# Cached outputs of a decoder step: transposes for the fold, an earlier place for the new keys' products, a later one for the next head's first far keys

**Profiler page.** How to read it: one execution, slowest core, us unless ns; L and a number is a source line. 1 busy time by engine, 2 the same in 40 slices (tenths; PEclk the granted TensorE clock), 3 DMA queues, 4 the chain that set the end, 5 groups by cost and what they waited for, 6 DMA issues and landing times.

```text
span 2359.6 us, 43881 instructions
## 1 busy us (share of the span) xinstructions
PE 2285.6 (97%) x17409; PEld 2239.8 (95%) x17409; DVE 1599.9 (68%) x2107; ACT 910.5 (39%) x1320; POOL 255.2 (11%) x458
## 2 busy tenths in 40 slices
PE   7999999999999999999998999999999989999997
PEld 7999999999999999999997899999889989999996
DVE  7667877777777777778755767766676756553435
ACT  5444444444444444444432343334333432332221
POOL 0100000000000000000012222222222110001000
PEclk9999999999999999999999999999999999999998
DMA  5443433344343333434357678768766574334333
GB/s 173 132 132 110 125 116 112 112 123 124 110 126 110 118 113 120 121 113 146 117 157 240 208 232 246 223 192 244 241 199 195 187 231 121 122 122 130 107 103 114
DMA packets 400521, 357.94 MB, mean 152 GB/s; under 512 B 15851, under 2 KB 360043, under 8 KB 398667
## 3 DMA queue, kind: packets, MB, share of 16 engines
q1 hardware_dynamic: 363168, 206.28, 29.9%
q0 software_dynamic: 37168, 148.95, 19.7%
HBM read 308.75 MB, written 46.41 MB: 151 GB/s over the span
## 4 chain that ended last, share of the span: by engine, by line
PE 87%; DMA 5%; DVE 5%; issue 2%; ACT 1%; SPq 0%; DVEq 0%; ACTq 0%
PE acc L746 48%; PE acc L818 29%; DMA raw<-in_w_in 2%; PE scp L904 2%; PE turn L890 1%; DMA cache<-in_cache_v 1%; PE scp L878 1%; PE turn L842 1%; DMA raw<-in_w_o_b 1%; PE acc L798 1%; PE turn L755 1%; DVE prod L1572 1%; PE scp L914 1%; DVE far L1573 1%; DMA xs<-in_x_t 1%
## 5 line engine op out<-in xcount | busy, mean ns | idle before, releaser
L746 PE MATMUL acc<-xh,wph 128*128 128x288 f32 x2856 | 849.9, 298 | 7.8 <-issue 7.1
L746 PE MATMUL acc<-xl,wph 128*128 128x288 f32 x2856 | 842.6, 295 | 0.0
L746 PE MATMUL acc<-xh,wpl 128*128 128x288 f32 x2856 | 839.7, 294 | 0.0
L746 PEld LDWEIGHTS acc<-xh,wph 128*128 128x128 f32 x2856 | 535.2, 187 | 9.6 <-issue 8.5
L746 PEld LDWEIGHTS acc<-xh,wpl 128*128 128x128 f32 x2856 | 537.8, 188 | 0.0
L746 PEld LDWEIGHTS acc<-xl,wph 128*128 128x128 f32 x2856 | 536.3, 188 | 0.0
L1368 DVE TENSOR_TENSOR wl<-raw,wh 128x512 fp32r<-128x512 f32 x256 | 176.5, 690 | 341.4 <-ACT wh L1048 341.1
L1048 ACT ACTIVATE wh<-raw 128x512 fp32r<-128x512 f32 x256 | 161.0, 629 | 520.4 <-PE acc L818 448.8
L818 PE MATMUL acc<-xh,wh 128*128 128x288 f32 x1024 | 239.6, 316 | 7.3 <-DVE wl L1368 7.3
L818 PE MATMUL acc<-xl,wh 128*128 128x288 f32 x1024 | 224.6, 301 | 0.0
L818 PE MATMUL acc<-xh,wl 128*128 128x288 f32 x1024 | 224.6, 301 | 0.0
(11 more groups left out here) (233 smaller groups left out, 3601.3 us busy)
## 6 DMA issues: line engine op xcount, KB each, us to landing
raw<-in_w_in SPq DMA_DIRECT2D x128, 256.0 KB, 5.5
cache<-in_cache_v POOLq DMA_DIRECT2D x64, 448.0 KB, 5.3
w_a<-in_w_in SPq DMA_DIRECT2D x52, 512.0 KB, 3.8
w_c<-in_w_in SPq DMA_DIRECT2D x52, 512.0 KB, 3.8
w_b<-in_w_in SPq DMA_DIRECT2D x52, 512.0 KB, 3.9
w_d<-in_w_in SPq DMA_DIRECT2D x52, 512.0 KB, 4.2
ones<-in_ones_k POOLq DMA_DIRECT2D x64, 256.0 KB, 4.0
raw<-in_w_out SPq DMA_DIRECT2D x64, 256.0 KB, 2.7
```

Of the source, the lines that this page charges most:

```text
L746: done = pe.matmul(bank, w[ring][:, k, :], a[x][:, k, :], start=(j in (0, 1, 3, 5) and k == 0 and t == 0), stop=(k == HK - 1 and t == 2), ...
```

**Old kernel.**

- Time of 3 runs: 2363.94 us median (2356.49 to 2372.04)
- Span of the profiled execution: 2359.6 us
- TensorE matmul (PE) busy: 2285.6 us (97%)
- VectorE (DVE) busy: 1599.9 us (68%)
- ScalarE (ACT) busy: 910.5 us (39%)
- GpSimd (POOL) busy: 255.2 us (11%)
- Mean granted TensorE clock: 0.986

**Reference program.**

```python
def dilated_attn_sample(q, k_new, v_new, k_cache, v_cache, window, dil):
    T, dh = q.shape[1], q.shape[-1]
    band = window // dil
    Wc = k_cache.shape[1]
    k_all = jnp.concatenate([k_cache, k_new], axis=1)
    v_all = jnp.concatenate([v_cache, v_new], axis=1)
    idx = Wc + jnp.arange(T)[:, None] - dil * jnp.arange(band + 1)[None, :]
    ...
    s = jnp.einsum('bthe,btjhe->bthj', q, kg) * (dh ** -0.5)
    ...
    o = jnp.einsum('bthj,btjhe->bthe', p, vg) / den[..., None]
```

**Patch.**

- `sample_out` turns each 16x128 block of `osm` with a transpose, to 128x16. VectorE then adds the two halves of 8 columns with a reduction over them (`halves_at`). The matrix `fold` is gone.
- The products of the new tokens' values with their probabilities leave `sample_out` and become `new_out`, at step 34. They go to another place in PSUM, `new_at`, in the second bank of `turn`.
- `far_ones` for the next head's b = 0 moves from step 28 to step 30.

```diff
-SLOT_ONES = [28, 38, 0, 2, 5, 9, 14, 18]
+SLOT_ONES = [30, 38, 0, 2, 5, 9, 14, 18]
...
+SLOT_NEW = 34
...
-        fold = sb("fold", [2 * DEC_T, DEC_T], base + 1184 - 32)
...
+        new_at = turn[:, 1, 3 * P:3 * P + SAMP]
+        halves_at = scp[:, 0:2 * SAMP].rearrange("p (b w t) -> p b t w", b=DEC_B, w=2)
...
+                def new_out():
+
+                    pe.wait_ge(turn_read, turn_no(f, ("pts", 1)))
+                    for g in range(GROUPS):
+                        pe.matmul(new_at, vN[par][g][0:SAMP, 4, :], psn[0:SAMP, g, :],
+                                  start=(g == 0), stop=(g == GROUPS - 1))
+
                 def sample_out():
                     bank_free("sample_out")
-                    for g in range(GROUPS):
-                        pe.matmul(scp[:, SEQ:SEQ + SAMP], vN[par][g][0:SAMP, 4, :], psn[0:SAMP, g, :],
-                                  start=(g == 0), stop=(g == GROUPS - 1))
                     for b in range(DEC_B):
-                        done = pe.matmul(scp[:, DEC_T * b:DEC_T * (b + 1)], osm[:, b * P:(b + 1) * P], fold[:],
-                                         start=True, stop=True)
+                        done = pe.transpose(scp[:, 2 * DEC_T * b:2 * DEC_T * (b + 1)], osm[:, b * P:(b + 1) * P],
+                                            ident[0:2 * DEC_T, 0:2 * DEC_T])
                     done.then_inc(scored, 1)
...
+                        if s == SLOT_NEW:
+                            new_out()
...
-                                v.tensor_tensor(fold[:], ident[0:2 * DEC_T, 0:DEC_T], ident[0:2 * DEC_T, DEC_T:2 * DEC_T],
-                                                ALU.add).then_inc(zeroed, 1)
...
-                            links.then(v.tensor_copy(otmp[:], scp[:, SEQ:SEQ + SAMP]))
-                            v.tensor_tensor(otmp[:], otmp[:], scp[:, 0:SAMP], ALU.add).then_inc(score_read, 1)
+                            links.then(v.tensor_reduce(otmp[:].rearrange("p (b t) -> p b t", b=DEC_B), halves_at,
+                                                       mybir.AxisListType.X, ALU.add))
+                            v.tensor_tensor(otmp[:], otmp[:], new_at, ALU.add).then_inc(score_read, 1)
```

**Outcome.** New time over old: 0.990, so faster.

The changed kernel took 2336.95 us (median of 4 runs, 2335.47 to 2339.6) against 2361.49 us of the kernel before in 4 runs. The ratio is 0.990, with a 95% interval of 0.988 to 0.992: 24.5 us less.

A forecast was written before the change was run, and what follows sets the result against it. The prediction took TensorE, busy 97% of the span, and its waits to bound the kernel. Savings of 9 us (fold), 4.5 us (wait, half kept) and 1 us (filling) sum to 14.5 us, giving 2350 us, range 2336 to 2363.

The forecast's parts named there:

- No term for the granted clock: Behind step 39: the forecast counted TensorE's passes and waits only, and gave its clock no size.
- The passes of the fold, 9 us: Fold of cached outputs: eight single-record transposes replace 16 passes per head, 1.1 us less per head, 9 us in all.
- The new keys' products cost the same at step 34 and fill about 1 us of waits: Moved from step 39, they may fill part of TensorE's 5.8 us of waits for low value parts; 1 us counted.
- The wait for the split of the probabilities goes, 9 us: Far keys move from step 28 to 30, which should remove TensorE's seven waits, 9.0 us, 1.3 us at most.
- Half of the gain, 4.5 us, comes back: Behind step 30: the far keys' 2.43 us on VectorE stand ahead of the third low value part, returning 4.5 us.
- the clock: Behind step 39: most of the gain is eight 1.2 GHz stretches going, 12 to 14 us; no chance given.
- the wait at step 30: Far keys' move: the wait is the larger part of the gain, 9 us or more, clock no part; no chance given.

**Why the prediction was right in direction and too small.**

Main cause of the measured 24.5 us: TensorE makes fewer passes at the end of each head's frame and no longer waits for the split of the probabilities into high and low parts, and, what the forecast had no term for, its clock no longer falls behind step 39. In the traces (23.3 us apart) these are 10.7 us for the passes, 10.2 us for the wait, of which 4.7 came back just behind it, and 5.0 us in the stretch behind step 39. With the step-39 edits alone (transposes, and new keys' products moved) the kernel was 11.5 us faster than before; with the far keys' move alone it was 10.1 us faster, and putting that move back in the changed kernel cost 11.0 us. The forecast had 10 and 4.5 us for them, 14.5 us in all; 2336.95 us is at the edge of its 2336 to 2363, and 24.5 us are just over the 1% within which it put a chance of 0.85. Step by step, by the traces over all eight heads:

- *No term for the granted clock.* This step failed: the forecast added up passes and waits and put at nothing, without a reason, what the clock takes behind step 39, though the page before shows a mean granted clock of 0.986. Before, a run of 2.8 us of small passes stood there (0.9 us of new keys' products, 1.9 us of fold), and at its end TensorE was granted 1.2 GHz in place of 2.4 for 3.4 us in all eight heads. The changed kernel shows none of these falls, and the time from step 39 to the next prompt scores fell by 5.0 us in sum. With the new keys' products moved alone, the clock fell in some heads and not in others, with the same passes: that time was 8.82 to 8.85 us with a fall, 8.02 or 8.29 without. So a fall costs 0.5 to 0.8 us here. It is not the 1.7 us of half the clock, since at the full clock TensorE reaches the prompt scores before VectorE has read the early scores, and waits 0.55 us or more.
- *The passes of the fold, 9 us.* Right, a little low. Per head the 16 passes took 1.88 us, the eight transposes advance TensorE by 0.59 us; over eight heads 10.7 us. With each transpose made twice, 0.5 us per head came back in full.
- *The new keys' products cost the same at step 34 and fill about 1 us of waits.* Moved alone they saved 2.1 us there; in the changed kernel 0.2 us are left of it.
- *The wait for the split of the probabilities goes, 9 us.* Right, a little low. The stretch to the first cached product fell from 10.7 to 9.2 us in six heads and from 9.7 to 8.4 us in the first, 10.2 us in all.
- *Half of the gain, 4.5 us, comes back, because the far keys' 2.43 us then stand ahead of the third low part of the cached values.* The size was met, 4.7 us, but by luck: five of seven heads lost nothing, the first lost 3.2 us and the fifth 1.5 us. In a head that loses nothing that part starts 5.3 us behind the small transposes, before 6.5 us, since the split ahead of it starts 2.4 us sooner; and the row that the forecast read (the part starts 2.7 us behind the split, not 2.6) has VectorE idle for 1.58 us just before the part. The delay comes only where VectorE waits for a late weight part (a part of the gate products' weights, whose transfer lands late) ahead of the far keys: 3.63 us in the first head and 2.52 in the fifth, 0.92 us at most in the others. In three other profiled executions with the far keys at step 30 the amount was 3.5, 4.3 and 6.4 us.
- Another 1.9 us of the difference lie between the first prompt scores and the last prompt product, where late weight parts cost different heads in every execution: 1.5 to 6.3 us in one or two heads of each trace here. That the change made them shorter is not shown.

The forecast's own terms thus measured 10.7 + 0.2 + 10.2 - 4.7 = 16.4 us, against 14.5; the clock's 5.0 and the 1.9 us make up the 23.3 us of the traces.

With the far keys' move alone, the further profiled execution was 9.1 us shorter than that of the kernel before: 9.6 us of waiting gone, 3.5 us back, and 3.0 us less in the stretch behind step 39, where the clock fell in three heads instead of eight. So the clock has a part in that move's 10.1 us as well. The moves are not additive: the new keys' products alone brought 7.8 us, the transposes alone 9.6 us, both together 11.5 us. That the two share the clock's gain would fit, but is not shown. So of the two explanations, the clock and the wait at step 30, each holds a part and neither the whole.

The Trainium skill, page "TensorE: Matmul & The Clock Gate", section "HAM oscillation — how this bites in real kernels", puts such falls down to gaps in which TensorE idles. At step 39 the traces differ: TensorE's records fill 2.00 of each 2.00 us before and in the fall. Between the first and the last step 39 the eight traces hold seven other falls, and those agree with the page: each comes in or just behind 1.9 to 3.7 us in which TensorE waits for another engine (five other such waits, of 1.7 to 2.8 us, brought none). The same page, section "Part 4: PE-mode transpose", says that transposes do not count as busy in the way that products do, by which the clock could have fallen behind the transposes as well. No trace here shows that, for runs of 0.66 us (eight transposes) and 1.16 us (sixteen): no fall stands behind them.

What stays open is why the clock falls behind the fold in some heads and not in others. The run of 2.8 us did it in eight heads of eight in the kernel before, and, in two executions with only the far keys moved, in seven and in three; the fold's 1.9 us alone did it in four. So it is not shown that the length of the run decides. What is shown is that it happened in 22 of 32 heads with the fold and in none of 32 with the transposes. The profiled execution of the kernel before had a mean granted clock of 0.986, near the low end of the 0.985 to 0.990 of its other runs, so the clock's part may be smaller in those.

**What to carry to other kernels.**

Look at the granted clock in short windows behind every run of small passes, even where TensorE is never idle: a change that replaces the run can also bring back the full clock for the products behind it, and a forecast that counts passes alone has no term for that. Then ask which engine arrives next, since here VectorE's wait kept 0.55 us of what the clock gave back. When a piece of work is moved behind another on an engine that works in order, what comes back depends on what that engine waits for just ahead of it, so read that wait in several frames, the first one too, before halving a gain.

**What the hardware showed that was not expected.**

The granted clock fell while TensorE was busy: in 19 of the 22 falls at step 39 its records leave no gap in the 4 us before, in the three others, all in the last head, 0.5 to 0.6 us. All 22 stand within 1.2 us of the end of the fold's 16 passes of 8 columns, in four traces with 8, 7, 4 and 3 falls in eight heads; behind eight or sixteen 16-column transposes, in four other traces, there is none. One program was granted different clocks from execution to execution: the kernel before had a mean of 0.985 to 0.990 over 16 runs, and the changed kernel 0.990 to 0.993 over 4.
